# Squares of four norms summed over channel chunks on GpSimd, one matmul over partitions in place of eight

**Profiler page.** The page is one execution under the profiler, slowest core; times in us unless marked ns, Lnnn a source line. Parts: engine busy times, 40 slices in busy tenths (PEclk is TensorE's granted clock), DMA queues, the critical chain, the costliest instruction groups (busy, mean ns, idle before and its releaser), DMA issues.

```text
span 1095.8 us, 17497 instructions; the slowest of 8 cores (1089.1 to 1095.8 us)
## 1 busy us (share of the span) xinstructions
PE 968.1 (88%) x4872; PEld 458.8 (42%) x4872; DVE 441.0 (40%) x716; ACT 387.6 (35%) x743; POOL 420.9 (38%) x433
## 2 busy tenths in 40 slices
PE   1768989649978898679999999999999999999996
PEld 0224554324444444334444444444444444444443
DVE  2288423813844837653453413322222222222345
ACT  2266533534445444454565311211111111111343
POOL 3666036227456375222112565433222333322210
PEclk9889999889999999789999999999999999999998
DMA  8999540281040022202400771003600400000114
GB/s 151 286 200 199 95 78 1 87 186 45 39 117 1 1 78 77 39 1 78 77 1 1 122 125 24 1 1 55 100 1 1 77 1 1 1 1 2 77 78 154
DMA packets 16598, 72.94 MB, mean 67 GB/s; under 512 B 2560, under 2 KB 4736, under 8 KB 12032
## 3 DMA queue, kind: packets, MB, share of 16 engines
q0 software_dynamic: 4896, 32.70, 18.3%
q1 hardware_dynamic: 11616, 39.13, 10.9%
HBM read 89.85 MB, written 14.68 MB: 95 GB/s over the span
## 4 chain that ended last, share of the span: by engine, by line
PE 69%; DVE 10%; issue 6%; DMA 6%; ACT 4%; POOL 2%; DVEq 0%; SPq 0%; ACTq 0%; POOLq 0%
PE psum L349 28%; PE psum L703 19%; PE psum L639 4%; PE psum L657 3%; PE psum L344 3%; DVE sb_scr L1148 3%; PE psum L564 3%; PE psum L486 2%; DMA sb_xt<-x 2%; DMA sb_xt<-xp 2%; PE psum L758 2%; PE psum L363 2%; DMA vo_spill<-sb_xt 1%; DVE sb_scr L1307 1%; PE psum L438 1%
## 5 line engine op out<-in xcount | busy, mean ns | idle before, releaser
L349 PE MATMUL psum<-sb_scr,sb_wreg 128*128 128x512 bf16 x1312 | 304.9, 386 | 18.4 <-DVE sb_scr L1148 10.5
L1296 DVE TENSOR_TENSOR sb_xt<-sb_xt,psum 128x512 f32<-128x512 f32 x184 | 124.0, 684 | 328.8 <-PE psum L703 284.3
L1751 POOL TENSOR_TENSOR sb_scr<-sb_scr 128x512 bf16<-128x512 f32 x128 | 132.3, 1040 | 243.3 <-ACT sb_scr L1102 243.3
L1579 POOL TENSOR_TENSOR sb_scr<-sb_xt 128x512 bf16<-128x512 f32 (+1 forms) x132 | 142.2, 1095 | 212.9 <-PE psum L344 155.1
L349 PEld LDWEIGHTS psum<-sb_scr,sb_wreg 128*128 128x128 bf16 x1312 | 128.3, 99 | 177.9 <-issue 32.3
L1102 ACT ACTIVATE sb_scr<-psum 128x512 f32<-128x512 f32 x128 | 76.4, 597 | 348.3 <-PE psum L349 328.6
L703 PE MATMUL psum<-sb_scr,sb_wreg 128*128 128x512 bf16 x736 | 162.6, 379 | 0.2
L1148 DVE SCALAR_TENSOR_TENSOR sb_scr<-sb_xt,sb_gains,psum 128x512 bf16<-128x512 f32 x128 | 86.9, 741 | 76.4 <-ACT psum L797 76.4
L703 PEld LDWEIGHTS psum<-sb_scr,sb_wreg 128*128 128x128 bf16 x736 | 72.0, 98 | 87.2 <-issue 1.6
L344 PE MATMUL psum<-sb_scr,sb_ones 128*128 128x512 bf16 (+1 forms) x160 | 58.3, 400 | 41.0 <-POOL sb_scr L1579 30.2
L639 PE MATMUL psum<-sb_wreg,sb_scr 128*128 128x512 bf16 x256 | 63.8, 407 | 6.5 <-DVE sb_scr L1148 6.3
(11 more groups left out here) (145 smaller groups left out, 1046.2 us busy)
## 6 DMA issues: line engine op xcount, KB each, us to landing
sb_wreg<-w_ff POOLq DMA_DIRECT2D x12, 1024.0 KB, 12.9
sb_xt<-xp SPq DMA_DIRECT2D x16, 512.0 KB, 16.3
sb_xt<-x SPq DMA_DIRECT2D x16, 512.0 KB, 13.9
y<-sb_xt SPq DMA_DIRECT2D x16, 512.0 KB, 3.0
sb_wreg<-w_in POOLq DMA_DIRECT2D x5, 1024.0 KB, 19.4
sb_scr<-w_ff POOLq DMA_DIRECT2D x4, 1024.0 KB, 16.3
sb_wreg<-w_xk POOLq DMA_DIRECT2D x2, 1024.0 KB, 17.7
sb_scr<-w_xv POOLq DMA_DIRECT2D x2, 1024.0 KB, 17.5
```

The lines of the kernel that those rows point to most:

```text
L349: ins = pe.matmul(bank[b], w[:, kc, c0:c0 + 128], src[:, kc, :], start=(kc == 0), stop=(kc == 7))
L1296: v.tensor_tensor(x[:, dc, :], x[:, dc, :], bank[b], ALU.add).then_inc(s_res, 1)
L1579: p.tensor_tensor(sq_at(n, kc)[:, 0:w], src[:, kc, :], src[:, kc, :], ALU.mult).then_inc(s_sq, 1)
L1751: p.tensor_tensor(uT[c % 2][:, fc, :], r, r, ALU.mult).then_inc(s_u, 1)
```

**Timings so far.**

| what | value |
|---|---|
| time, median of 3 runs | 1096.11 us (1095.03 to 1098.82) |
| the profiled execution's own time | 1097.29 us |
| its span (slowest core, core 2) | 1095.8 us |
| spans of the 8 cores | 1089.1 to 1095.8 us |
| PE matmul busy | 968.1 us (88%), 4872 instructions |
| POOL busy | 420.9 us (38%), 433 instructions |
| DVE, ACT busy | 441.0 us (40%), 387.6 us (35%) |
| chain that ended last | PE 69%, DVE 10%, issue 6%, DMA 6%, ACT 4%, POOL 2% |
| granted clock of PE, mean | 0.960 on core 2, 0.953 to 0.964 over the cores |

**Reference program.**

```python
def rmsnorm(x, g):
    xf = x.astype(jnp.float32)
    y = xf * lax.rsqrt(jnp.mean(xf * xf, axis=-1, keepdims=True) + EPS)
    return (y * g.astype(jnp.float32)).astype(x.dtype)

def reference(x, mem, ...):            # x (4, 4096, 1024) float32
    h = rmsnorm(x, norm_mix_g[l])
    z = jnp.einsum('bsd,de->bse', h, w_in[l])
    ...                                # gated linear recurrence and causal pooling
    x = x + jnp.einsum('bse,ed->bsd', mixed, w_out[l])

    hq = rmsnorm(x, norm_x_g[l])       # norms X0 to X3, one for each tile of 512 tokens
    hm = rmsnorm(mem, norm_mem_g[l])
    xq = jnp.einsum('bsd,dhe->bshe', hq, w_xq[l])
    ...                                # cross-attention, 4 heads, 256 memory tokens
    x = x + jnp.einsum('bshe,hed->bsd', att, w_xo[l])

    hf = rmsnorm(x, norm_ffn_g[l])     # norms F0 to F3
    u = jnp.square(jax.nn.relu(jnp.einsum('bsd,df->bsf', hf, w_ff1[l])))
    x = x + jnp.einsum('bsf,fd->bsd', u, w_ff2[l])
    return rmsnorm(x, final_norm_g)    # norms Z0 to Z3
```

**Change tried.** For X2, X3, F0 and F1 POOL squares each chunk into a float32 buffer and adds it to a float32 accumulator, 8 multiplications and 7 additions; the last addition writes bfloat16. Each of the 15 steps waits by a semaphore for the one before. PE does one matmul by ones for each of the four norms, after piece X2 of the round (in round 3 after `att_out(3, 1)`). The two float32 buffers are halves of a scratch tile that the recurrence used. The other norms stay as they were.

```diff
--- before.py
+++ after.py
@@ -22,6 +22,7 @@
 NORMS = (["P0", "P1", "P2", "P3", "M", "m0", "m1", "m2", "m3"] + [f"X{a}" for a in range(4)]
          + [f"F{a}" for a in range(4)] + [f"Z{a}" for a in range(4)])
 NI = {n: i for i, n in enumerate(NORMS)}
+SUMMED = ("X2", "X3", "F0", "F1")
 GAIN = {"P": G_MIX, "M": G_MEM, "m": G_MIX, "X": G_X, "F": G_FFN, "Z": G_FIN}
 
 XT = [1, 2, 3, 0]
@@ -216,6 +217,7 @@
         s_sq = sem("sq_pool")
         s_sq0 = sem("sq_first")
         s_sqz = sem("sq_act")
+        s_acc = sem("sq_sum")
         s_sum = sem("norm_sum")
         s_nln = sem("norm_ln")
         s_rs = sem("norm_rs")
@@ -342,6 +344,12 @@
                 else:
                     pe.wait_ge(s_sq, sq_n(n, kc))
                 pe.matmul(bank[nb(n)][:, 0:w], ones[:], sq_at(n, kc)[:, 0:w], start=(kc == 0), stop=(kc == 7)).then_inc(s_sum, 1)
+
+            def sums_one(n):
+
+                need_hT(nb_before(n))
+                pe.wait_ge(s_sq, sq_n(n, 7))
+                pe.matmul(bank[nb(n)], ones[:], sq[0], start=True, stop=True).then_inc(s_sum, 8)
 
             def proj(key, name, read, w, c0, src):
                 b = take(key, name, read)
@@ -706,14 +714,7 @@
 
             for a in range(4):
                 nxt = ("X2", "X3", "F0", "F1")[a]
-                todo = list(range(8))
-
-                def one():
-                    if todo:
-                        sums(nxt, todo.pop(0))
-
                 att_T(a, 3, "X")
-                one()
                 if a < 3:
                     for piece in ("S0", "X0", "X1", "S1", "X2", "T0", "X3", "S2", "X4", "T1", "X5", "S3", "X6", "T2", "X7"):
                         k = int(piece[1])
@@ -723,13 +724,14 @@
                             att_T(a + 1, k, "X")
                         else:
                             att_out(a, k)
-                        one()
+                        if piece == "X2":
+                            sums_one(nxt)
                 else:
                     for k in range(8):
                         ff1(0, k, "F0")
-                        one()
                         att_out(3, k)
-                        one()
+                        if k == 1:
+                            sums_one(nxt)
 
 
             for c in range(16):
@@ -1578,6 +1580,30 @@
                         p.wait_ge(s_sum, i - 7)
                     p.tensor_tensor(sq_at(n, kc)[:, 0:w], src[:, kc, :], src[:, kc, :], ALU.mult).then_inc(s_sq, 1)
 
+            acc_steps = [0]
+
+            def squares_sum(n, src, ready):
+
+                acc, sqf = Lb[:, 0], Lb[:, 1]
+
+                def step(out, a, b, op):
+                    if acc_steps[0]:
+                        p.wait_ge(s_acc, acc_steps[0])
+                    acc_steps[0] += 1
+                    p.tensor_tensor(out, a, b, op).then_inc(s_acc, 1)
+
+                ready(0)
+                p.wait_ge(s_sq, 8 * NI[n] - 4)
+                step(acc, src[:, 0, :], src[:, 0, :], ALU.mult)
+                for kc in range(1, 8):
+                    ready(kc)
+                    step(sqf, src[:, kc, :], src[:, kc, :], ALU.mult)
+                    if kc < 7:
+                        step(acc, acc, sqf, ALU.add)
+                p.wait_ge(s_acc, acc_steps[0])
+                p.wait_ge(s_sum, 8 * NI[n])
+                p.tensor_tensor(sq[0], acc, sqf, ALU.add).then_inc(s_sq, 8)
+
             def loaded(slot, nth):
                 def ready(kc):
                     if kc % 2 == 0:
@@ -1725,16 +1751,16 @@
             kd_of(3, 1)
             decayed_q(3, 1)
             squares("X1", xa(1), after_resid(1))
-            squares("X2", xa(2), after_resid(2))
+            squares_sum("X2", xa(2), after_resid(2))
             wait_full(("out", 3, 7))
             load_ff(1)
             load_ff(2)
-            squares("X3", xa(3), after_resid(3))
-            squares("F0", xa(0), after_att(0))
+            squares_sum("X3", xa(3), after_resid(3))
+            squares_sum("F0", xa(0), after_att(0))
             wait_full(("S", 3, 3, 1))
             load_ff(3)
             load_ff(4)
-            squares("F1", xa(1), after_att(1))
+            squares_sum("F1", xa(1), after_att(1))
             wait_full(("X4", 2, 7))
             load_ff(5)
             wait_full(("T", 3, 3))
```

**Outcome.** The kernel needs nearly the same time, 0.36% more.

The changed kernel takes 1100.32 us (median of 7 runs) against 1096.11 us before, a ratio of 1.0036 with a 95% interval of 1.0025 to 1.0047. It is slower by 0.36%. Here and in the experiments the ratios and intervals leave out executions in which part of the chip ran slower; the medians count them, and without them they would be 1093.1 us in place of 1093.88 for the first experiment, 1093.3 in place of 1093.5 for the third and 1096.2 in place of 1096.55 for the kernel before beside them.

What follows compares the result with a forecast made beforehand. The prediction took PE, all but continuously busy in the attention rounds, as the bound: -6.1 us for dropped sums, +6.0 for PE standing at F1 and about +1.3 for the clock gave 1097.3 us, range 1093.5 to 1101.5.

Steps and rivals of the forecast that it cites:

- The saving on TensorE, 28 matmuls of 0.22 us, 6.1 us: Attention rounds: PE is almost continuously busy, so dropping 28 norm sums saves 6.1 us, 4.6 of it before round 3.
- X2, X3 and F0 are free on POOL: Attention rounds: inputs are there long before PE asks and POOL is idle, so these three norms should cost nothing.
- F1 gives nearly all of it back: Round 3: POOL starts F1 after two loads, so PE stands about 6 us, leaving -0.1 us of the saving.
- 1.2 us for a step of the chain: POOL: each of a norm's 15 dependent steps takes 1.2 us, so a norm takes about 18 us.
- The clock, 1.3 us: PE behind F1's wait: the granted clock falls once, more likely than not, costing 1.7 us, about 1.3 us expected.
- The strongest rival to the forecast: Steps 1.3 us or more beside VectorE, F1 20 or more, two low-clock stretches: about 1100.5 us; slower by over 0.3%, chance 0.26.

Runs made afterwards that it cites:

- the first experiment: F1 put back to eight squares and eight matmuls, X2, X3 and F0 keeping the change; against the kernel before: 1093.88 us, ratio 0.9975.
- the third: The whole change with POOL's 15 steps of F1 put ahead of the two weight loads; against the kernel before: 1093.5 us, ratio 0.9973.

**Why the prediction was right on the mechanism and low on its size.**

The main cause of the slower kernel is one wait. POOL starts the 15 steps of F1, the norm whose sum TensorE makes in the last of the four attention rounds, only behind two weight loads, which wait for the last scores of the round before, and it needs 19.5 us for them. TensorE asks for the result sooner: it stands for 5.5 us (5.7 from the end of what it had issued) and then runs most of its next eight matmuls at half the clock, 3.08 us in place of 1.89. The same change with POOL's 15 steps put ahead of those loads, with not an instruction more or less, had neither, and took 1093.5 us in place of 1100.3 (ratios to the kernel before 0.9973 and 1.0036).

**The saving on TensorE, 28 matmuls of 0.22 us, 6.1 us: right.** A norm sum costs its 0.216 us from start to start, not the 0.38 us of its length, since matmuls overlap. With the F1 wait removed, by putting its steps ahead of the loads, the stretch from the start of the first attention round to the first sum of the next norm, F2, took 133.7 us in place of 138.15 (median of eight cores). That is 4.45 us less, 6.05 saved and 1.6 us more of low clock.

**X2, X3 and F0 are free on POOL: right.** With F1 alone put back to eight squares and eight matmuls the kernel took 1093.88 us, 0.25% less than before. POOL ran these chains while it would have been idle, and no wait of TensorE for them appears.

**F1 gives nearly all of it back: right in kind, short in size.** The prediction placed the wait where it stands, for the reason that the runs show. It cost 7.3 us, more than the 6.05 saved: POOL was to end at 616.9 us (621.5 less 4.6) and ended at 618.2. With F1 alone in the new form the kernel took 1103.44 us, 0.76% more than before.

**The step that was off: 1.2 us for a step of the chain.** That came from four dependent additions of POOL, 4.88 us. The 15 steps took 19.5 us, not 18, 1.30 us each: 2.60 us for a square and an addition. The row it was taken from mixes two prices. Its four additions add a tile to itself shifted by 1, 2, 4 and 8 elements, with 527, 525, 521 and 513 elements a partition. By shape, before the change (the last two) and after it (the squares and the additions of the new form):

```profile
L1651 POOL TENSOR_TENSOR sb_scr<-sb_scr 128x521 f32<-128x521 f32 x8 | 8.4, 1053 | 1.1
L1651 POOL TENSOR_TENSOR sb_scr<-sb_scr 128x513 f32<-128x513 f32 x4 | 5.1, 1268 | 0.6
```

```profile
L1593 POOL TENSOR_TENSOR sb_scr<-sb_xt 128x512 f32<-128x512 f32 x32 | 33.3, 1040 | 22.7 <-DVE sb_xt L1298 18.8 <-POOL sb_scr L1605 0.2
L1593 POOL TENSOR_TENSOR sb_scr<-sb_scr 128x512 f32<-128x512 f32 x24 | 30.4, 1266 | 3.7 <-POOL sb_scr L1593 0.4
```

Shifted by 1, 2 or 4 elements an addition takes 1.05 to 1.06 us, shifted by 8 it takes 1.27, though it is the shortest. The seven additions of a norm read the two halves of one scratch tile, 512 elements apart, and take 1.27 us each, and the next step starts 1.42 us after one; a square, with one input read twice, takes 1.04 us and the next step starts 1.18 us after it. 8 x 1.18 + 7 x 1.42 = 19.4 us. So three of the four additions behind the 1.2 us were of the cheap kind, and none of the seven here is. That the distance between the two inputs makes the difference fits these rows; no run tried it alone. The Trainium skill, page GPSIMD Engine Reference, section 3.1, gives 4,497 ns for a GpSimd addition of 2,048 float32 elements a partition; a quarter of it is 1.12 us, an estimate for 512, against the 1.27 us of the trace. By the trace an addition takes 13% more than this estimate, and the figure does not have the hand-over between dependent steps, 0.15 us here.

**The clock, 1.3 us: right in size.** Behind the wait the granted clock was the low one, 1.2 GHz in place of 2.4, and cost 1.2 us for the eight matmuls and 0.2 us for the F1 matmul, 1.4 together. The prediction had one low stretch of 1.7 us, weighed by its chance. A second low stretch, 1.6 us at the start of the last round, came on all eight cores; none had it before. In the changed kernel it lies ahead of the wait and is hidden by it, since TensorE would only have waited longer: with the other three norms put back and F1 alone in the new form there was no such stretch, and the wait was 6.9 us instead of 5.5. So the account is -6.05 for the matmuls, +7.3 for the chain of POOL (5.7 standing, 1.6 at the low clock), +1.4 behind it: +2.65 us, against 2.6 measured on the stretch. The prediction had -6.1, +6.0 and +1.3, so the chain of POOL is the term that was too small, by 1.3 us.

The measured difference of the whole kernel is 0.36%, 3.9 us, with an interval of 2.7 to 5.2 us, and 2.6 us are accounted for. In the two profiled executions that is all: their slowest cores begin the stretch at 503.62 and 503.49 us, the stretch is 2.48 us longer after the change and the span 2.5 us. The other 1.3 us of the medians are not located. The cores begin the stretch between 497 and 504 us before the change and between 492 and 504 after it, and the time is that of the slowest; that spread is the likely place, and no run here separates it.

The forecast of 1097.3 us was 3.0 us low, and the time fell inside the range of 1093.5 to 1101.5; the outcome, slower by over 0.3%, had been given a chance of 0.26. The class given 0.60, within 0.3%, did not come. The strongest rival to the forecast is what came nearest: it had steps of 1.3 us, 20 us or more for F1, two low stretches and 1100.5 us. The steps took 1.30 us and F1 19.5, but of two low stretches only the one behind the wait cost anything. Nor does work beside VectorE, which the rival named, explain the 1.3 us: every one of the 24 additions on line 1593 in the profiled trace took 1.26 to 1.27 us.

**What to carry to other kernels.**

Moving a reduction from a busy TensorE to an idle GpSimd pays only if the result is there when it is asked for: sum the dependent chain from the moment at which that engine is free to start, in its own instruction order, to the moment of use, and do it for each instance, since three of four were free here and the fourth cost more than all saved. When one is late, look first at what stands ahead of it in the slow engine's list: a wait for something unrelated (here two load issues, behind 46 us of idleness) can be put behind it at no cost. (The two loads went out 94 us after the start of the stretch in either order.) Price dependent steps from start to start, with the hand-over and in the form that they will have, and add the low clock behind a long wait, here 1.4 us behind 5.5 us and 2.6 behind 6.9.

**What the runs showed of the hardware that was not expected.**

**A short wait and the clock.** The same wait does not always cost the same. The attention rounds are numbered 0 to 3; rounds 1, 2 and 3 open with TensorE waiting 1.54 to 1.57 us for ScalarE, in every kernel and on every core. Before, the matmuls behind it ran at the low clock in round 1 on 7 of 8 cores (5.30 us for sixteen in place of 3.61) and never in rounds 2 and 3. In the four kernels whose rounds 0 to 2 lost 21 matmuls they did so in rounds 2 and 3 on all eight cores, and in round 1 on one to four; with F1 alone changed, whose rounds 0 to 2 have the old length, the picture was nearly the old one, round 1 on all eight cores and round 2 on one. So a saving of 1.5 us in each of rounds 0 to 2 came with 1.6 us more of low clock in all, behind unchanged waits. The Trainium skill, page TensorE: Matmul & The Clock Gate, section "What's actually happening", says that the window in which the chip watches TensorE's activity runs freely and does not start with the kernel, and that the moment of the change therefore depends on where in it the first matmul lands. Where a pause falls may matter in the same way, but this alone does not explain the pattern: the eight cores of the changed kernel reach round 3 at times up to 11 us apart and all behave alike. Whether it is the position in time or the fewer matmuls between the waits that does it was not tried and stays open.

The low clock behind the long wait did not last equally either: on core 0 the pieces behind it lost 1.2 us where the wait was 5.5 us, and 2.5 us where it was 6.9 us.

**Two prices for one addition.** A float32 addition of some 512 elements a partition on GpSimd took 1.05 to 1.06 us with its inputs 1, 2 or 4 elements apart and 1.27 us with them 8 or 512 apart, in the rows above.
